# Delta rule with unnormalised query and key rows: the key norm goes into beta and the values, the query norm into the epsilon of the head norm

## What was changed

The broadcasts, the reciprocal of the rows and the eight multiplications are taken out. The 8 rows of sums (with epsilon) are transposed to tokens by three small transposes between the second and third tile of z. With r the key norm of a token and head, beta is divided by r squared and the values are multiplied by r as they leave PSUM, on VectorE instead of ScalarE. Query rows stay as they are, so the output is larger by the query norm times the square root of 128; the epsilon of the head norm is multiplied by the square of that.

```diff
@@ TensorE
-                tokens_product("z", l, lambda k: ring_in[slot][:, k, :])
+                tokens_product("z", l, lambda k: ring_in[slot][:, k, :], tiles=(0, 1))
+                ps, ready = take(pe, ("sums", l))
+                drained(pe, ("ss", l))
+                for t in range(T):
+                    mm = pe.transpose(ps[:, t * 8:(t + 1) * 8], u_gdn[0:8, SUMS_AT + COL[t]:SUMS_AT + COL[t] + P], c("ident")[0:8, 0:8])
+                mm.then_inc(ready, 1)
+                tokens_product("z", l, lambda k: ring_in[slot][:, k, :], tiles=(2,))
                 chunk_end["z", l, 0] = ("z", l, T - 1)
-                for m in range(8):
-                    ps, ready = take(pe, ("norm", l, m))
-                    if m == 0:
-                        pe.wait_ge(sem("norms_inverse"), l + 1)
-                    pe.matmul(ps[:, 0:CW], c("ident")[0:8, m:m + 1].broadcast_to([8, P]), u_gdn[0:8, 1552:1552 + CW],
-                              start=True, stop=True).then_inc(ready, 1)
...
-                drained(pe, ("norm", l, 7))
+                pe.wait_ge(sem("silu_done"), (l + 1) * 12)
@@ GpSimd
                             pool.wait_ge(sem("log_decay"), l + 1)
-                            drained(pool, ("norm", l, 7))
+                            drained(pool, ("sums", l))
@@ ScalarE
-                act.activation(u_gdn[0:8, 1552:1552 + CW], ps[0:8, 0:CW], ACT.Sqrt, bias=small[0:8, 1010:1011]).then_inc(free, 1)
+                act.activation(u_gdn[0:8, SUMS_AT:SUMS_AT + CW], ps[0:8, 0:CW], ACT.Identity, bias=small[0:8, 1010:1011]).then_inc(free, 1)
                 gate_in(act, "z", l, zv)
+                act.wait_ge(sem("sums_in"), l + 1)
+                act.activation(col(KROOT, 12).rearrange("p (t h) -> p t h", t=T), token_sums[:, :, H:], ACT.Sqrt).then_inc(sem("k_roots"), 1)
...
-                    for n, v in (("k", ktok), ("v", vtok)):
-                        ps, free = full(act, (n + "tok", l, t))
-                        act.activation(v[:, t, :], ps[:, :], ACT.Copy).then_inc(free, 1)
+                    ps, free = full(act, ("ktok", l, t))
+                    act.activation(ktok[:, t, :], ps[:, :], ACT.Copy).then_inc(free, 1)
@@ VectorE, head norm
-                dve.tensor_scalar(col(SS, 12), col(SS, 12), 1.0 / P, EPS, ALU.mult, ALU.add).then_inc(sem("branch_var"), 1)
+                if br == 0:
+                    means = col(SS, 12).rearrange("p (t h) -> p t h", t=T)
+                    dve.scalar_tensor_tensor(out=means, in0=means, scalar=1.0 / P, in1=token_sums[:, :, 0:H], op0=ALU.mult, op1=ALU.add)\
+                        .then_inc(sem("branch_var"), 1)
+                else:
+                    dve.tensor_scalar(col(SS, 12), col(SS, 12), 1.0 / P, EPS, ALU.mult, ALU.add).then_inc(sem("branch_var"), 1)
@@ VectorE, ahead of the delta stage
-                drained(dve, ("ss", l))
-                dve.reciprocal(u_gdn[0:8, 1552:1552 + CW], u_gdn[0:8, 1552:1552 + CW]).then_inc(sem("norms_inverse"), 1)
-                for m in range(8):
-                    ps, free = full(dve, ("norm", l, m))
-                    dve.scalar_tensor_tensor(out=qk[:, m, 0:CW], in0=qk[:, m, 0:CW], scalar=P ** -0.5 if m < 4 else 1.0,
-                                             in1=ps[:, 0:CW], op0=ALU.mult, op1=ALU.mult).then_inc(free, 1)
+                ps, free = full(dve, ("sums", l))
+                dve.tensor_copy(col(SUMS, 24), ps[:, 0:24]).then_inc(free, 1)
+                drained(dve, ("sums", l))
+                dve.reciprocal(col(KINV, 12).rearrange("p (t h) -> p t h", t=T), token_sums[:, :, H:]).then_inc(sem("sums_in"), 1)
+                link(dve.tensor_scalar(token_sums[:, :, 0:H], token_sums[:, :, 0:H], EPS * P, None, ALU.mult))
+                dve.wait_ge(sem("sums_in"), l + 1)
+                for d in range(DIR):
+                    beta = col(BETA, 24).rearrange("p (t e h) -> p t e h", t=T, e=DIR)[:, :, d, :]
+                    ins = dve.tensor_tensor(beta, beta, col(KINV, 12).rearrange("p (t h) -> p t h", t=T), ALU.mult)
+                link(ins)
...
+                dve.wait_ge(sem("k_roots"), l + 1)
+                for t in range(T):
+                    ps, free = full(dve, ("vtok", l, t))
+                    dve.tensor_tensor(h4(vtok[:, t, :]), h4(ps[:, :]), wide(col(KROOT + t * H, H), P), ALU.mult).then_inc(free, 1)
```

More of the change, by code:

```diff
@@ L155, in program @@
         lrt = sb("lrt", TOK, 33)
-        small = sb("small", 1060 + 2 + 3 * T)
+        small = sb("small", 1060 + 2 + 3 * T + 24)
         s_gdn = sb("s_gdn", DIR * W5)
@@ L237, in program @@
         AB, EXPA, LAM, LPROD, SS, RS, NM, SUMP, RP, ST, MV, RTR, GSEL, NMR = 192, 216, 224, 228, 360, 376, 392, 396, 400, 228, 428, 440, 1062, 1068
+        SUMS, KROOT, KINV, SUMS_AT = 404, 1071, 1083, 1552
+        token_sums = col(SUMS, 24).rearrange("p (t m) -> p t m", t=T)
         filled = [0] * 8
```

## The computation

```python
def _rmsnorm(x, g):
    xf = x.astype(jnp.float32)
    return xf * lax.rsqrt(jnp.mean(xf * xf, -1, keepdims=True) + EPS) * g.astype(jnp.float32)

def _l2norm(x):
    return x * lax.rsqrt(jnp.sum(x * x, -1, keepdims=True) + EPS)
...
    qkv = jax.nn.silu(_short_conv(gdn_qkv, conv_w)).astype(f32)
    q, k, v = jnp.split(qkv, 3, axis=-1)
    q = _l2norm(heads(q, GDN_DK)) * GDN_DK ** -0.5
    k = _l2norm(heads(k, GDN_DK))
...
    # _gated_delta_chunked:
    # S_t = exp(g_t)(I - b_t k_t k_t^T) S_{t-1} + b_t k_t v_t^T, o_t = S_t^T q_t
    o_f, s_f = _gated_delta_chunked(q, k, v, beta[0], g[0], s0[:, 0])
    o_b, s_b = _gated_delta_chunked(_flip(q), _flip(k), _flip(v), _flip(beta[1]), _flip(g[1]), s0[:, 1])
    o_gdn = (o_f + _flip(o_b)).transpose(0, 2, 1, 3)
    o_gdn = (_rmsnorm(o_gdn, gdn_g) * jax.nn.silu(gdn_z.astype(f32)).reshape(B, T, GDN_HEADS, GDN_DV)).reshape(B, T, MIX_W)
```

## The kernel as it stood

| | before |
|---|---|
| timed runs, median (lowest to highest), us | 2123.46 (2120.64 to 2123.61) |
| profiled execution, its own span, us | 2124.9 |
| TensorE busy | 1882.3 us, 89% |
| VectorE busy | 876.6 us, 41% |
| ScalarE busy | 429.3 us, 20% |
| GpSimd busy | 225.4 us, 11% |
| chain that ended last | PE 67%, DMA 15%, DVE 11%, ACT 3% |

### Its profile

The page is one execution under the profiler, slowest core; times in us unless marked ns, Lnnn a source line. Parts: engine busy times, 40 slices in busy tenths (PEclk is TensorE's granted clock), DMA queues, the critical chain, the costliest instruction groups (busy, mean ns, idle before and its releaser), DMA issues.

```text
span 2124.9 us, 21020 instructions
## 1 busy us (share of the span) xinstructions
PE 1882.3 (89%) x7753; PEld 1012.2 (48%) x7753; DVE 876.6 (41%) x1867; ACT 429.3 (20%) x803; POOL 225.4 (11%) x239
## 2 busy tenths in 40 slices
PE   6999999989999958879599999998899996988983
PEld 3556666445444434225254766654544443434541
DVE  1537757737353340000563676574721134000006
ACT  1131152142000221111213212413300013111111
POOL 2223320000000000000002333100000000000000
PEclk8999999989999979999799999999999997999996
DMA  9621011453454369989722011125353226998393
GB/s 330 229 94 29 12 60 40 155 182 139 131 185 180 145 232 419 422 350 399 312 80 89 1 40 55 45 94 203 115 183 111 107 113 228 415 422 328 155 420 153
DMA packets 108573, 393.17 MB, mean 185 GB/s; under 512 B 6563, under 2 KB 6947, under 8 KB 83793
## 3 DMA queue, kind: packets, MB, share of 16 engines
q1 hardware_dynamic: 97456, 355.74, 44.4%
q0 software_dynamic: 11040, 36.43, 4.9%
HBM read 369.06 MB, written 23.08 MB: 185 GB/s over the span
## 4 chain that ended last, share of the span: by engine, by line
PE 67%; DMA 15%; DVE 11%; ACT 3%; issue 2%; SPq 1%; POOL 0%; DVEq 0%; POOLq 0%; ACTq 0%
PE bank L461 24%; DMA s_gla<-in_exp_w_up 8%; PE bank L998 8%; PE bank L632 6%; PE bank L584 6%; PE bank L911 6%; PE bank L1019 3%; DMA ring<-in_exp_w_gate 2%; DMA qkvp<-token_rows,row_index 1%; PE bank L648 1%; PE bank L499 1%; DMA shared<-expert_rows 1%; DMA expert_rows<-shared,row_home 1%; PE bank L804 1%; PE bank L814 1%
## 5 line engine op out<-in xcount | busy, mean ns | idle before, releaser
L461 PE MATMUL bank<-ring,xt_gla 128*128 128x512 f32 x1248 | 544.1, 597 | 1.9 <-ACT xt_gla L1632 1.9
L461 PEld LDWEIGHTS bank<-ring,xt_gla 128*128 128x128 f32 x1248 | 237.6, 191 | 298.4 <-issue 296.0
L998 PE MATMUL bank<-ring,shared 128*64 128x512 f32 x960 | 220.8, 607 | 18.6 <-POOLq L1362 17.1
L998 PEld LDWEIGHTS bank<-ring,shared 128*64 128x64 f32 x960 | 105.2, 140 | 116.2 <-issue 43.2
L2251 DVE TENSOR_TENSOR shared<-shared,bank 128x512 f32<-128x512 f32 x20 | 21.1, 1055 | 324.3 <-PE bank L998 324.3
L1019 PE MATMUL bank<-xt_gla,shared 128*64 128x512 f32 x320 | 144.5, 605 | 0.9 <-POOLq L1362 0.9
L632 PE MATMUL bank<-shared 128*128 128x128 f32 x1024 | 128.2, 282 | 10.1 <-DVE shared L1933 8.9
L632 PEld LDWEIGHTS bank<-shared 128*128 128x128 f32 x1024 | 121.3, 192 | 22.9 <-DVE shared L1933 15.0
L584 PE MATMUL bank<-xt_gla,ring 128*128 128x384 f32 x384 | 124.3, 487 | 2.2 <-DVE xt_gla L1728 2.2
L911 PE MATMUL bank<-ring,qkvp 128*128 128x512 f32 x288 | 124.7, 593 | 0.0
L1777 DVE SCALAR_TENSOR_TENSOR xt_gla<-ring,scol,xt_gla 128x512 f32<-128x512 f32 x168 | 112.3, 742 | 0.0
(11 more groups left out here) (378 smaller groups left out, 2265.7 us busy)
## 6 DMA issues: line engine op xcount, KB each, us to landing
ring<-in_w_in SPq DMA_DIRECT2D x32, 2048.0 KB, 10.2
ring<-in_exp_w_gate SPq DMA_DIRECT2D x64, 1024.0 KB, 15.5
ring<-in_w_mod SPq DMA_DIRECT2D x24, 2048.0 KB, 8.3
ring<-in_exp_w_up SPq DMA_DIRECT2D x32, 1024.0 KB, 18.1
xt_gla<-in_exp_w_down SPq DMA_DIRECT2D x32, 1024.0 KB, 21.6
s_gla<-in_exp_w_up SPq DMA_DIRECT2D x16, 1024.0 KB, 22.8
qkvp<-in_exp_w_down SPq DMA_DIRECT2D x16, 1024.0 KB, 19.8
xt_gla<-in_exp_w_up SPq DMA_DIRECT2D x16, 1024.0 KB, 19.4
```

Source lines behind the costliest of these rows:

```text
L461: mm = pe.matmul(ps[:, 0:width], xtv[:, k, t * P:(t + 1) * P], w_of(k), start=(k == 0), stop=(k == KC - 1))
L998: mm = pe.matmul(ps[u * SLOTS:(u + 1) * SLOTS, :], xg[:, at:at + SLOTS], w[u][:, k, :], start=(part == k == 0), stop=(part == 1 and k == 3))
```

## Measured

Faster: a run takes 0.76% less time than it did.

The changed kernel took 2109.57 us (median of four runs, 2106.48 to 2153.24), the kernel before 2123.53 us in the same job: a ratio of 0.9924, 95% interval 0.9896 to 0.9952. The run of 2153.24 us had a granted clock of 0.913 where the others had 0.96; the ratio leaves it out, and the median of the other three is 2106.85 us. The profiled execution spans 2110.3 us where before it spanned 2124.9.

A forecast was written before the change was run, and what follows sets the result against it. TensorE was taken to bound the kernel where the change acts. Broadcasts of 14.7 us less 2.0 us of transposes save 12.7 us, clock and GpSimd cancelling; forecast 2110.5 us, with 2104 to 2117.5 holding it 8 times in 10.

The forecast's parts named there:

- The removed broadcasts are on the path: TensorE between z and the decay sums: removing the norm broadcasts saves 8.11 us in layer 1 and 6.60 us in layer 0.
- VectorE's scalings are not: VectorE after the broadcasts: the eight scalings are no link of the chain of waits, so removing them counts for nothing.
- The added transposes: TensorE inside the z product: three small transposes of the sums cost 0.7 to 1.3 us a layer, say 1.0.
- Clock and GpSimd cancel: Before the delta stage: full clock on decay sums and transposes wins 1 to 3 us a layer; GpSimd's late rows offset it.
- the sum: Both layers on TensorE: 14.7 us of broadcasts removed less 2.0 us of transposes added, a saving of 12.7 us.
- Everything later shifts with it: After the row matmuls: everything later waits for the delta stage and should move earlier with it; no separate size given.
- The way to no gain: Delta stage: low clock moves onto score and filler matmuls, values wait for ScalarE's square root and table loads; 2125 us.

## Review

### Why the prediction was right, and what made the 14 us

I predicted 2110.5 us, in 2104 to 2117.5, and the kernel took 2109.57 us. The main cause: eight matmuls a layer, each of which broadcast one of 8 rows to 128 partitions, stood on TensorE, for which everything behind them waits, and they also brought its clock down for the work that followed. With those matmuls alone put back into the changed kernel, results unread, the time rose from 2109.57 to 2124.52 us, level with the kernel before (ratio 1.0001, 0.9986 to 1.0016).

**The removed broadcasts are on the path: right.** I counted 14.7 us for them. From their start to that of the decay sums the trace before shows 142.65 - 136.12 = 6.53 and 1166.42 - 1158.31 = 8.11 us, 14.6 in all, and they are gone.

**VectorE's scalings are not: right.** I counted nothing for the eight multiplications that were taken out. With the reciprocal and the eight multiplications put back on VectorE alone the kernel took 2108.13 us, and TensorE's stretch from z to the delta stage was 28.35 and 28.23 us, against 28.35 and 28.24 without them.

**The added transposes: mis-sized, harmless.** For the three small transposes inside z I took 1.0 us a layer. From the start of z to the decay sums TensorE took 21.18 and 21.19 us where z alone took 20.80: 0.4 us a layer.

**Clock and GpSimd cancel: the terms were right, the sizes too small.** I expected 1 to 3 us a layer from decay sums and transposes at full clock and let a new wait eat it: the first matmuls of the delta stage (the row matmuls) need rows from GpSimd, which come late. From the start of the decay sums to the row matmuls the trace before took 8.02 and 8.13 us; after, the same work ends after 4.30 us in both layers. That is 3.7 and 3.8 us won. The wait for GpSimd takes back 2.87 and 2.76 us, so they cancel but for 0.9 and 1.1 us. With GpSimd's row products moved ahead of its scaling of the gate, the stretch fell to 25.32 and 25.79 us and the kernel took 2104.57 us, so most of that wait was not time that another engine needed anyway.

**What the sum hid: 4.2 of the 14.6 us were already clock.** With matmuls of the same 386 columns but 128 partitions in the place of the broadcasts, the clock stayed at 1.00 and the eight took 5.19 us in either layer. Taken as the price of the broadcasts at full clock, that makes their work 10.4 us in two layers; the other 1.3 and 2.9 us of their time came from the clock, which fell while they ran. For the stretch on TensorE from the start of z to the first matmul of the delta stage, us:

| term | layer 0 | layer 1 |
|---|---|---|
| broadcasts, at full clock | -5.2 | -5.2 |
| broadcasts, time added by the fallen clock | -1.3 | -2.9 |
| decay sums and transposes at full clock | -3.7 | -3.8 |
| transposes of the sums, added | +0.4 | +0.4 |
| wait for GpSimd, new | +2.9 | +2.8 |
| sum | -6.9 | -8.7 |
| measured: 28.35 - 35.35, 28.24 - 37.04 | -7.0 | -8.8 |

The clock is the larger part: 11.7 us against 10.4 us of matmul work. The time shows it too: with the 128-partition matmuls in place, as many columns of work as the broadcasts, the kernel took 2114.91 us, 8.8 us less than the 2123.69 us of the kernel before beside it. Layer 1 wins more because the clock fell earlier in its broadcasts (0.66 against 0.82 over them).

**Everything later shifts with it: right to about 1 us.** The stretches give 15.8 us and the profiled spans differ by 14.6. The rest is spread over the parts outside them: 1.9 us longer up to z in layer 0, 1.5 us shorter from the delta stage of layer 0 to z of layer 1, 0.8 us longer from the delta stage of layer 1 to the end. What made these was not tested; whole runs of the kernel before differ by more (2120.64 to 2124.62 us).

**How near the number came is partly luck.** The sum was 14.7 - 2.0 = 12.7 us, which from 2123.46 gives 2110.8 us, and I wrote 2110.5 without a reason for the difference. The stretches gave 3.1 us more than the sum: 2.0 us because clock and GpSimd did not quite cancel, and 1.2 us because the transposes cost less. Against 2106.85 us, the median of the three runs that the ratio counts, the forecast was 3.6 us too high, well inside the range but not as near as 2109.57 looks.

**The way to no gain did not occur.** I had feared that the low clock would fall on the score and filler matmuls of the delta stage instead, and that the values would hold it up. TensorE idles for 2.8 us in front of the delta stage, yet in the windows of this trace the granted clock stays at 1.00 from z to 30 us into the stage. The values, which now wait for ScalarE's square root, did not keep the pace of their transposes, as I had assumed: in layer 1 these end at 1156.42 us, and VectorE multiplies the values from 1157.67 to 1159.56. It cost nothing, because VectorE then waited 0.75 us for the row matmuls, which GpSimd had held up.

On the clock, the Trainium skill, page "TensorE: Matmul & The Clock Gate", Part 1, says that the gate is set by how busy the array has been. If busy means that an instruction is in flight, these traces show that it is not the whole of it: in the kernel before TensorE had one in flight for all of the 8.10 us of the broadcasts in layer 1, and the clock fell from 1.00 to 0.50 (0.66 on average), while 128-partition matmuls in their place, in flight as steadily, kept 1.00. By that reading the clock would have stayed up; the measurement decides here. Whether it is the number of partitions or the values multiplied that matters, the runs don't tell apart for certain: the deep matmuls also read other data. But the 8-partition matmuls brought the clock down with either content of their rows, the inverse norms in the kernel before and the sums of squares in the run that put them back.

### What to carry to other kernels

Look at the granted clock of the stretch behind a group of shallow matmuls (few partitions), not only at their own time: here the group was worth 10.4 us of work and 11.7 us of clock. Here a factor per token and head could be moved past a linear recurrence into operands that are one column per head, which turned a broadcast over partitions into a small transpose; it is worth looking for elsewhere. When TensorE arrives earlier, read who arrives last: here GpSimd, whose products were late because of their place in its list, and a reordering took that wait away but for 0.32 us.

### What the runs showed of the hardware

The fallen clock slowed even matmuls of four columns by about two: the twelve passes of the decay sums took 2.72 us at a granted clock of 0.50 (1.2 GHz) and 1.40 us at 1.00 (2.4 GHz).

VectorE's subtraction of two 128x24 tensors took 0.18 us before and 2.32 us after, with nothing in its operands changed. In the changed kernel it starts at 1154.15 us, during GpSimd's scaling of the gate (1152.99 to 1156.43), and ends 0.04 us after it:

```profile
1154.15 2.32 DVE L1888 TENSOR_TENSOR small<-small 128x24 f32<-128x24 f32 x1
```

In the run with GpSimd's list reordered the gate's last tile was scaled in 1.27 us; the subtraction met only the last 0.10 us of that and took 0.18 us again:

```profile
1145.14 1.27 POOL L1295 TENSOR_TENSOR shared<-shared,par 128x512 f32<-128x512 f32 x1 [1.32 <-ACT shared L429]
```

```profile
1146.31 0.18 DVE L1898 TENSOR_TENSOR small<-small 128x24 f32<-128x24 f32 x1
```

The Trainium skill, page "GPSIMD Engine Reference", section 1, says that GpSimd's SBUF interfaces are shared with VectorE, with contention for instructions that read two SBUF tensors. The subtraction is one, and the 2.32 us agree with that; the copies just before it, which read PSUM, kept their 0.18 us. In the changed kernel this delay lay beside GpSimd's own: ScalarE's first copy of keys, which it held up, began at 1156.86 us, while the row matmuls waited for GpSimd until 1159.03 us.
